# Probability-value products in split fp32r with stacked values, and the probabilities scaled by two per-partition numbers per head on POOL

## The diff under test

The values are split once into a high and a low part, each fp32r, stacked as 128 stationary columns. ACT writes the high part of every piece of transposed probabilities and DVE the low part, both fp32r. PE multiplies each block of stacked values by the high and the low part, for all heads of a unit at once, and for a pair of units (two heads, i of 4 to 7) in one call, so 256 or 512 columns are moved at a time. The output then comes in two halves of the partitions, which ACT copies and DVE adds. The compressed branch is done likewise. The multiplication of 1/sum by the gate leaves DVE; POOL multiplies each head's probabilities by the two numbers in one tensor_scalar each. There are three slots of transposed probabilities instead of two. The residual x comes back from DRAM only once the attention's output has been split. Buffers are moved accordingly (not shown).

```diff
+    act.wait_ge(st.gate_t, 1)
+    act.wait_ge(st.h_ready, KC * 5)
+    act.activation(st.vhl[:, :, :, :, 0:HD].rearrange("p b n g d -> p (b n g) d"),
+                   st.v[:, :, :, :].rearrange("p b n (g d) -> p (b n g) d", d=HD), ACT.Copy).then_inc(st.v_hi, 1)
...
+    dve.wait_ge(st.v_hi, 1)
+    dve.tensor_tensor(st.vhl[:, :, :, :, HD:P].rearrange("p b n g d -> p (b n g) d"),
+                      st.v[:, :, :, :].rearrange("p b n (g d) -> p (b n g) d", d=HD),
+                      st.vhl[:, :, :, :, 0:HD].bitcast(F32).rearrange("p b n g d -> p (b n g) d"),
+                      ALU.subtract).then_inc(st.v_lo, 1)
...
+        n_pairs = 2 if i >= 4 else 1
+        for n in range(0, len(units), n_pairs):
+            pair = units[n:n + n_pairs]
+            if n_pairs == 2 and sum(it[0] in ("u", "su") for it in items) % PT_SLOTS == PT_SLOTS - 1:
+                pair = pair[::-1]
+            for j, unit in enumerate(pair):
+                items += [unit] + between.get(n + j, [])
...
+            for part in range(2):
+                pe.matmul(out[:, h * P:(h + 1) * P], st.vc_p[:, g, h, :], st.pct[:, i, g, part, :],
+                          start=(h == 0 and part == 0), stop=False)
...
+        both = plan.together[it]
+        if it != both[-1]:
+            return
...
+        if it[0] == "u":
+            i, br = it[1], it[3]
+            h = min(x[2] for x in both)
+            g, nb = h // 4, plan.blocks(it)
+            last = plan.last_unit[key] in both
+            slots = [plan.slot(x) for x in sorted(both, key=lambda x: x[2])]
+            nh = len(both) * plan.n_heads(it)
+            for b in range(nb):
+                for part in range(2):
+                    if len(both) == 2:
+                        pt = st.pt[part][:, slots[0]:slots[1] + 1:slots[1] - slots[0], b * P:(b + 1) * P]
+                    else:
+                        pt = st.pt[part][:, slots[0], 0:nh * nb * P].rearrange("p (j k) -> p j k", j=nh)[
+                            :, :, b * P:(b + 1) * P]
+                    ins = pe.matmul(out[:, (h % 4) * P:(h % 4 + nh) * P].rearrange("p (j t) -> p j t", j=nh),
+                                    st.vhl[:, br, plan.first_block(it) + b, g, :], pt, start=False,
+                                    stop=(last and b == nb - 1 and part == 1))
...
+def pt_high(act, copy, st, plan, it):
+
+    if it[0] == "su":
+        return take_sample_piece(act, copy, st, plan, it, 1)
+    pt_slot_free(act, st, plan, plan.unit[it])
     for pc in range(plan.first[it], plan.upto[it]):
-        if pc % 2 != parity:
-            continue
-        eng.wait_ge(st.pt_ready, pc + 1)
-        if un >= 2:
-            eng.wait_ge(st.pv_done, plan.upto[plan.units[un - 2]])
+        act.wait_ge(st.pt_ready, pc + 1)
         a, w = (pc - plan.first[it]) * 512, len(plan.pieces[pc]) * P
-        if it[0] == "su":
-            copy(st.pt[:, un % 2, 0:2 * P], st.acc[:, 4 + parity, 0:2 * P])
-            copy(st.pt[0:8, un % 2, 2 * P:3 * P], st.acc[0:8, 4 + parity, 2 * P:3 * P]).then_inc(st.pt_taken[parity], 1)
-        else:
-            copy(st.pt[:, un % 2, a:a + w], st.acc[:, 4 + parity, 0:w]).then_inc(st.pt_taken[parity], 1)
+        copy(st.pt[0][:, plan.slot(it), a:a + w], st.acc[:, 4 + pc % 2, 0:w]).then_inc(st.pt_hi[pc % 2], 1)
+
+
+def pt_low(dve, st, plan, it):
+
+    if it[0] == "su":
+        return take_sample_piece(dve, dve.tensor_copy, st, plan, it, 0)
+    for pc in range(plan.first[it], plan.upto[it]):
+        dve.wait_ge(st.pt_hi[pc % 2], plan.highs[pc])
+        a, w = (pc - plan.first[it]) * 512, len(plan.pieces[pc]) * P
+        dve.tensor_tensor(st.pt[1][:, plan.slot(it), a:a + w], st.acc[:, 4 + pc % 2, 0:w],
+                          st.pt[0][:, plan.slot(it), a:a + w].bitcast(F32), ALU.subtract).then_inc(
+            st.pt_taken[pc % 2], 1)
...
-        if plan.unit_at(n - 2):
-            take_pieces(act, copy, st, plan, plan.unit_at(n - 2), 1)
...
+                copy(st.osum[HD:P, group % 2, :], st.aux[0:HD, group % 2, :]).then_inc(st.o_half, 1)
...
+        if plan.unit_at(n - 2):
+            pt_high(act, copy, st, plan, plan.unit_at(n - 2))
...
-        pool.wait_ge(st.coef_step, 2 * un + 2)
-        pool.tensor_tensor(p, p, st.coef[:, un % 4, 0:nh].unsqueeze(2).to_broadcast([P, nh, w]), ALU.mult).then_inc(
-            st.p_ready, 1)
+        if it[0] == "su" and it[1:] == (0, 0):
+            pool.wait_ge(st.gs_in, 16 * NH)
+        pool.wait_ge(st.coef_step, un + 1)
+        for j in range(nh):
+            p = st.p[:, un % 3, j * stride:j * stride + w]
+            if it[0] == "u":
+                i, h, br = it[1:]
+                c = 3 * (h + j) + 1 + br
+                gate = st.gates[:, i, c:c + 1]
+            else:
+                s, br = it[1:]
+                gate = st.gs[:, s, 1 + br:2 + br]
+            ins = pool.tensor_scalar(p, p, st.coef[:, un % 4, j:j + 1], gate, ALU.mult, ALU.mult)
+        ins.then_inc(st.p_ready, 1)
...
-        dve.wait_ge(st.coef_step, 2 * un + 1)
-        if it[0] == "u":
-            i, h, br = it[1:]
-            gate = st.gates[:, i, :].rearrange("p (h b) -> p b h", b=3)[:, 1 + br, h:h + nh]
-        else:
-            s, br = it[1:]
-            if s == 0 and br == 0:
-                dve.wait_ge(st.gs_in, 16 * NH)
-            gate = st.gs[:, s, 1 + br:2 + br]
-        dve.tensor_tensor(coef, coef, gate, ALU.mult).then_inc(st.coef_step, 1)
...
+            if kind == "pct" and i < 8:
+                if plan.unit_at(n - 1):
+                    coefficients(plan.unit_at(n - 1))
+                dve.wait_ge(st.pct_hi, i + 1)
+                dve.tensor_tensor(st.pct[:, i, :, 1, :], s[:, 0:512].rearrange("p (g t) -> p g t", g=NKV),
+                                  st.pct[:, i, :, 0, :].bitcast(F32), ALU.subtract).then_inc(free, 1)
...
+            dve.wait_ge(st.o_half, i * NKV + g + 1)
+            low = st.aux[HD:P, group % 2, :].rearrange("p (c e t) -> p e c t", e=2, t=P)
+            high = st.osum[HD:P, group % 2, :].rearrange("p (c e t) -> p e c t", e=2, t=P)
+            for odd in range(2):
+                ins = dve.tensor_tensor(st.ot[HD * odd:HD * odd + HD, i, 2 * g:2 * g + 2, :], low[:, odd],
+                                        high[:, odd], ALU.add)
+            ins.then_inc(st.o_sum, 1)
...
-            take_pieces(dve, dve.tensor_copy, st, plan, plan.unit_at(n - 2), 0)
+            pt_low(dve, st, plan, plan.unit_at(n - 2))
...
+def sp_x_back(sp, st):
+
+    sp.wait_ge(st.h_ready, KC * 6)
     for k in range(KC):
-        if k == 6:
-
-            sp.wait_ge(st.pv_done, plan.upto[plan.first_unit[("p", 7, NKV - 1)]])
         sp.dma_start(st.x[:, k, :], st.x_spill[:, k, :]).then_inc(st.x_back[k], 16)
```

More of the change, by code:

```diff
@@ L177, in dve_split_x, with split_o_act, split_o_dve @@
         ins.then_inc(st.h_ready, 1)
+def split_o_act(act, st):
+    for k in range(KC):
+        act.activation(st.hhi[:, k, 0:TP].rearrange("p (i t) -> p i t", t=P), st.ot[:, :, k, :], ACT.Copy)
+        act.activation(st.hhi[:, k, TP:T], st.o8[:, k, :], ACT.Copy).then_inc(st.h_hi, 1)
+def split_o_dve(dve, st, stage):
+    for k in range(KC):
+        dve.wait_ge(st.h_hi, KC * stage + k + 1)
+        tiles = st.hhi[:, k, 0:TP].bitcast(F32).rearrange("p (i t) -> p i t", t=P)
+        dve.tensor_tensor(st.hlo[:, k, 0:TP].rearrange("p (i t) -> p i t", t=P), st.ot[:, :, k, :], tiles,
+                          ALU.subtract)
+        dve.tensor_tensor(st.hlo[:, k, TP:T], st.o8[:, k, :], st.hhi[:, k, TP:T].bitcast(F32),
+                          ALU.subtract).then_inc(st.h_ready, 1)
 def sums_done(n):
@@ L824 @@
 KC_LOADS, VC_LOADS = 3, 5
+PT_SLOTS = 3
 def heads_at_once(i):
@@ L880, in __init__ @@
         self.group = {g: n for n, g in enumerate(self.groups)}
+        self.highs, n_highs = {}, [0, 0]
+        for it in self.units:
+            for pc in range(self.first[it], self.upto[it]):
+                n_highs[pc % 2] += it[0] == "u"
+                self.highs[pc] = n_highs[pc % 2]
+        self.together, self.call = {}, {}
+        calls = 0
+        for n, it in enumerate(self.units):
+            if it in self.call:
+                continue
+            both = (it,)
+            if it[0] == "u" and it[1] >= 4:
+                both = (it, self.units[n + 1])
+                assert it[1] == both[1][1] and it[3] == both[1][3] and it[2] // 2 == both[1][2] // 2
+            for x in both:
+                self.together[x], self.call[x] = both, calls
+            calls += 1
         self.first_unit = {self.group_key(it): it for it in reversed(self.units)}
@@ L922, in samples_at, with slot @@
         return self.index[("su", NS - 1, 1)] + 6
+    def slot(self, it):
+        return self.unit[it] % PT_SLOTS
     def group_at(self, n):
@@ L937, in out_of_group, with bank_free @@
     if key[0] == "p":
-        return st.aux[:, group % 2, 0:2 * P].rearrange("p (c t) -> p c t", c=2)
+        return st.aux[:, group % 2, :]
```

(115 more changed lines are left out.)

62 lines of the change are left out of this document (30 added, 32 removed).

## The computation

```python
q = rmsnorm(qg[..., :N_HEADS * HEAD_DIM].reshape(B, T, N_HEADS, HEAD_DIM), q_norm)   # 16 heads of 64, 4 key heads
gates = jax.nn.sigmoid(qg[..., N_HEADS * HEAD_DIM:].reshape(B, T, N_HEADS, N_BRANCH))
...
o_c = einsum('bqgrn,bngd->bqgrd', p_c, vc)      # compressed blocks of 32 keys
imp = p_c.sum(axis=3) ...                       # chooses 8 blocks of 64 keys
s_s = einsum('bqgrd,bgqkd->bqgrk', qc, kg) * scale
p_s = masked_softmax(s_s, m_s)                  # chosen blocks
o_s = einsum('bqgrk,bgqkd->bqgrd', p_s, vg)
p_w = masked_softmax(s_w, m_w)                  # window of 512 keys
o_w = einsum('bqgrk,bkgd->bqgrd', p_w, wr[:, :, 1])
return gc[..., 0:1] * o_c + gc[..., 1:2] * o_s + gc[..., 2:3] * o_w
```

## Baseline

| | before |
|---|---|
| time, median of 3 (lowest to highest) | 3307.54 us (3303.72 to 3315.1) |
| the profiled execution's own time, and its span | 3303.47 us, 3301.6 us |
| granted clock of PE, mean | 0.964 |
| PE busy, share of the span | 3131.4 us, 95% |
| DVE busy | 1302.5 us, 39% |
| ACT busy | 780.0 us, 24% |
| POOL busy | 534.3 us, 16% |
| first and last product of probabilities and values (L1089) | 1578.7 us, 2408.2 us |
| first product with the chosen blocks' mask (tile i = 4, L1010) | 1835.8 us |
| passes of products of probabilities and values (L1089), whole program | 2112, 253.6 us |
| samples' products (L1102), inside tile i = 7 | 2239.1 to 2316.8 us |

### One profiled run, no edit

How to read it: one execution, slowest core, us unless ns; L and a number is a source line. 1 busy time by engine, 2 the same in 40 slices (tenths; PEclk the granted TensorE clock), 3 DMA queues, 4 the chain that set the end, 5 groups by cost and what they waited for, 6 DMA issues and landing times.

```text
span 3301.6 us, 49089 instructions
## 1 busy us (share of the span) xinstructions
PE 3131.4 (95%) x20363; PEld 2930.6 (89%) x20363; DVE 1302.5 (39%) x1937; ACT 780.0 (24%) x1455; POOL 534.3 (16%) x348
## 2 busy tenths in 40 slices
PE   7999999999999989989888999999999999999999
PEld 7999999999999989978766777766798999999999
DVE  6234252233333243475355555552434333322332
ACT  3001021111111122332444333332322111111111
POOL 3221400000000050000344434441332000000000
PEclk9999999999999999989789999996999999999999
DMA  3111111111111123200000000002111111111112
GB/s 118 43 41 38 51 39 39 45 44 44 44 44 38 44 78 125 67 30 29 36 1 1 1 1 1 20 1 85 55 51 39 45 45 44 38 44 44 44 38 80
DMA packets 52579, 142.12 MB, mean 43 GB/s; under 512 B 8602, under 2 KB 23834, under 8 KB 50970
## 3 DMA queue, kind: packets, MB, share of 16 engines
q1 hardware_dynamic: 52442, 140.22, 12.5%
HBM read 125.53 MB, written 18.73 MB: 44 GB/s over the span
## 4 chain that ended last, share of the span: by engine, by line
PE 85%; DVE 6%; issue 3%; POOL 3%; ACT 2%; DMA 1%; SPq 0%; ACTq 0%; POOLq 0%; DVEq 0%
PE acc L114 59%; PE acc L515 6%; PE aux L1089 6%; PE acc L1040 3%; PE acc L1005 2%; POOL p L1241 2%; PE acc L1006 2%; PE aux L1102 1%; DVE hlo L175 1%; DVE hidlo L415 1%; DVE r L412 1%; PE aux L1049 1%; PE acc L979 1%; PE acc L980 1%; PE acc L1010 1%
## 5 line engine op out<-in xcount | busy, mean ns | idle before, releaser
L114 PE MATMUL acc<-hhi,whi 128*128 128x364 f32 x2496 | 555.8, 331 | 36.4 <-DVE hlo L175 18.0
L114 PE MATMUL acc<-hlo,whi 128*128 128x364 f32 x2496 | 555.0, 331 | 0.0
L114 PE MATMUL acc<-hhi,wlo 128*128 128x364 f32 x2496 | 554.9, 331 | 0.0
L114 PEld LDWEIGHTS acc<-hhi,whi 128*128 128x128 f32 x2496 | 436.3, 190 | 41.6 <-issue 17.8
L114 PEld LDWEIGHTS acc<-hhi,wlo 128*128 128x128 f32 x2496 | 437.6, 190 | 0.0
L114 PEld LDWEIGHTS acc<-hlo,whi 128*128 128x128 f32 x2496 | 436.4, 190 | 0.0
L96 ACT ACTIVATE whi<-raw 128x1024 fp32r<-128x1024 f32 x168 | 177.2, 1055 | 1007.3 <-PE acc L114 1007.3
L423 DVE TENSOR_TENSOR x<-acc,x 128x1092 f32<-128x1092 f32 x128 | 165.9, 1296 | 477.3 <-PE acc L114 477.3
L1241 POOL TENSOR_TENSOR p<-p,coef 128x640 f32<-128x640 f32 (+5 forms) x192 | 268.3, 1398 | 512.4 <-DVE coef L1411 502.8
L114 PE MATMUL acc<-hidhi,whi 128*128 128x364 f32 x1536 | 343.6, 332 | 6.5 <-DVE hidlo L415 6.5
L114 PE MATMUL acc<-hidlo,whi 128*128 128x364 f32 x1536 | 340.1, 330 | 0.0
(11 more groups left out here) (193 smaller groups left out, 3723.3 us busy)
## 6 DMA issues: line engine op xcount, KB each, us to landing
raw<-in_w_units_dram SPq DMA_DIRECT2D x168, 512.0 KB, 3.2
rraw<-in_w_rows_dram SPq DMA_DIRECT2D x10, 1024.0 KB, 4.8
x<-in_xT_dram SPq DMA_DIRECT2D x8, 546.0 KB, 8.4
x_spill<-x SPq DMA_DIRECT2D x1, 4368.0 KB, 17.3
x<-x_spill SPq DMA_DIRECT2D x8, 546.0 KB, 5.4
out_yT_dram<-x SPq DMA_DIRECT2D x8, 546.0 KB
cc<-in_cmp_pool_dram SPq DMA_DIRECT2D x16, 256.0 KB, 2.7
out_s_win_dram<-in_cache_win_dram SPq DMA_DIRECT2D x1, 3968.0 KB
```

Source lines behind the costliest of these rows:

```text
L114: ins = pe.matmul(st.acc[:, 3 * m_set + n, 0:PIECE], w[:, slot, c:c + P], h[:, k, n * PIECE:(n + 1) * PIECE], start=(k == 0 and n_pass == ...
```

## Measured

The kernel now needs 3.1% more time.

| | before | after |
|---|---|---|
| time, median of 4 (lowest to highest) | 3308.49 us (3303.72 to 3315.1) | 3408.4 us (3405.34 to 3420.21) |
| ratio to before, 95% interval | | 1.0307 (1.0277 to 1.0338) |
| the profiled execution's own time, and its span | 3303.47 us, 3301.6 us | 3420.21 us, 3418.1 us |
| granted clock of PE, mean | 0.964 | 0.937 |
| first chosen-block mask (tile i = 4) | 1835.8 us | 1888.7 us |

The kernel is 100 us slower. The profiled execution after is the slowest of its four, so the two traces differ by 116.5 us, 16 us more than the medians. In them 52.9 us are lost by the first mask of tile 4, another 48.8 us by the last product, and 14.8 us behind it. The loss runs through the whole attention.

What follows compares the result with a forecast made beforehand. PE bounds the attention before; after, a cycle of waits between DVE and ACT was to hide PE's saving. Terms of 15, 20, 8 and 4 us gave 3307.5 + 47 = 3355 us, range 3255 to 3405 us.

Steps and rivals of the forecast that it cites:

- the ring: DVE and ACT waiting on each other in the attention: 3.3 against 3.04 us per 640-key step, some 15 us over tiles 4 to 7.
- all else in their order: Queries split, choice of blocks and halves copied on DVE and ACT, formerly hidden by PE: estimated 20 us more.
- 128 us of product work: Attention products on PE: 254 us before, some 125 us split, so about 128 us leave PE without reaching the end.
- the value split: Splitting the values ahead of the attention: adds some 8 us.
- the late x: Late return of the residual x: adds some 4 us.
- POOL's shorter scaling: POOL's scaling of the probabilities in the attention: claimed to be off the DVE and ACT cycle, with no time counted.
- The way to the other side: More slack in DVE and ACT, PE stays the bound: half to all of 128 us won, near 3230 us; faster 0.25.

## Afterwards

### Why the prediction was right in direction and too small in size

The prediction said 3355 us, 47 us slower, with 3255 to 3405 us as its range. The kernel took 3408.4 us, 100 us slower. The mechanism came as forecast: the saved work of PE didn't shorten the program, because the order of work on DVE and ACT came to bound it. Two terms of the sum failed, by about the same amount: 15 us for the ring between the two engines, which measured 57 to 64 us, and 20 us for all else in their order, of which the output halves alone measured 63 us. One gain that was left out of the sum, 35 us from POOL in the kernel before, hid a part of this.

**The main cause.** The change made DVE and ACT wait for each other twice in each step, and both work in the order of their lists. DVE took the maximum of the scores; ACT then took the exponential, and only behind it copied the high part of the transposed probabilities of two items earlier; DVE waited for that to write the low part, and only behind that took the next maximum. At the end of each group of four heads, ACT's copy of one output half and DVE's addition of the halves stood in the same turn. Moving only the high part ahead of the exponential brought the changed kernel from 3408.4 to 3344.3 us; moving the output halves out of the turn as well brought it to 3280.9 us, faster than the kernel before. No instruction was taken away, so 127 us of the time after were order, not work. Building only the ring into the kernel before, with its old products and schedule, made that kernel 57 us slower (3369.1 against 3312.4 us), though there a rewrite of every piece came with it.

In the trace of after, DVE's low part starts at 2067.79 us and its next maximum at 2068.73 us, though the scores that the maximum reads had been there since about 2067.2 us. The Trainium skill, "PSUM — Partial Sum Buffer", section "Engine vs sequencer instructions", says that the queues of ScalarE, VectorE and GpSimdE are strict FIFO; the trace agrees with it in that 2068.73 us.

**Step: 128 us of product work leave PE and don't reach the end. Right, with the work somewhat less.** The split products of 256 columns started 0.12 us apart at full clock in the trace after (2064.83, 2064.95, 2065.07 us), as forecast from a window of fp32r matmuls. The plain fp32 passes of before were taken at 0.120 us each, which is their busy time divided by their number. At full clock they follow closer:

```profile
2016.26 1.25 PE L1089 MATMUL aux<-pt,v 128*64 128x128 f32 x10
```

Ten passes take 1.25 us, of which the last by itself is 0.27 us (the median of one), so they start (1.25 - 0.27) / 9 = 0.11 us apart, as the median over the whole trace has it too. By that the change took an estimated 2112 x 0.11 - 127 = 105 us off PE at full clock, with 127 us for the 960 products of 256 columns at 0.12 us and the 48 of 512 at twice that. With half of the remaining products left out, the changed kernel took 3395.2 us, 13 us less for some 60 us of work.

**Step: the ring adds some 15 us to the 128 units of tiles 4 to 7. The mechanism was right, but this term failed.** Across the kernel, the ring cost 57 us when it was built into the kernel before, and the changed kernel won 64 us when it was cut. The ring's own time was well estimated: 3.3 us for 640 keys, and the quickest quarter of those steps after took 3.27 us or less. Three things made the term too small. First, its own working gives more: (3.3 - 3.04) x 80 = 21 us for the 80 units of 640 keys alone. Second, the loss was taken as the difference of two undisturbed periods, while the median distance from one maximum to the next rose by 0.35 us for 768 keys and by 0.5 to 0.6 us for the rest. Why it rose by more than the bare ring says is not shown by a run of its own; that a late piece could be caught up before and no longer can in the ring is a guess. Third, it counted nothing for tiles 0 to 3, and there the loss is nearly as large. The profiled executions, divided at three points (the copy of the first queries, the first product with the chosen blocks' mask in tile 4, the last product of probabilities and values), in us:

| kernel | up to the first queries | on to tile 4's first mask | on to the last product | behind it |
|---|---|---|---|---|
| before | 1552.7 | 283.1 | 572.4 | 893.4 |
| after | 1563.1 | 325.6 | 621.2 | 908.2 |
| after, high parts moved ahead of the exponential | 1562.2 | 314.9 | 561.2 | 907.0 |
| after, output halves moved as well | 1560.0 | 291.4 | 518.7 | 908.4 |
| before, with POOL's part alone | 1553.5 | 275.4 | 549.1 | 895.5 |
| before, with the ring built in | 1551.4 | 306.8 | 612.2 | 896.1 |

The change lost 42.5 us in the second column and 48.8 us in the third; the ring built into the kernel before lost 23.7 and 39.8 us of its own. Moving the high parts gave back 10.7 and 60.0 us, moving the output halves 23.5 and 42.5 us more. The traces of before and after differ by 116.5 us and the medians by 100, so the differences between these two rows are some 16 us too large in all.

**Step: what else DVE and ACT do in their order adds 20 us. This term failed by as much as the one before.** It put the copying and adding of output halves, the split of the queries and the choice of blocks into one guess. The output halves alone were worth 63 us (3344.3 to 3280.9 us), once the high parts had been moved. The rows fit this: 0.59 us for the copy and 0.87 us for the two additions lie in the turn in 32 steps, (0.59 + 0.87) x 32 = 47 us before any hand-over, and the changed kernel's DVE waited another 45.8 us in 24 of them.

**Step: the value split adds 8 us, the late x 4 us. The first was nearly right, the second too small.** The split of the values stood bare in the chain of waits, 3.6 us on ACT and 4.4 us on DVE, and the first queries were ready 10.4 us later than before (1563.1 against 1552.7 us). Behind the attention 14.8 us were lost, not 4: the prediction had counted the return of x, but not the third unit of weights behind it in the queue, for which PE's weight loads waited 10.7 us.

**Step: POOL's shorter scaling is off the ring, and so has no term. Off the ring, yes, but not without worth.** Put alone into the kernel before, together with the multiplication that left DVE for it, it brought 35 us (3312.4 to 3277.2 us); the transposes' wait for POOL fell from 61.4 to 42.6 us. What it is worth within the changed kernel no run shows. The changed kernel, which adds the split products with their ring, their halves, the value split and the late x, took 131 us more than the kernel that has POOL's part alone. Put together, the measured parts are 57 to 64 us for the ring, 63 for the halves, 10 for the value split, 15 behind the attention, less 35 for POOL: 110 to 117 us, where 100 us were measured. They come from different kernels and needn't add up exactly.

**The way to the other side.** The prediction named it with 3230 us: PE stays the bound and the saved products are won. It did not happen as the change was made. With both hand-overs moved, the kernel took 3280.9 us, 32 us under before, but no better than the 3277.2 us of POOL's part alone. The table above says where the saved work went. From tile 4's first mask to the last product the kernel with both moves is 30 us shorter than the one with POOL's part alone (518.7 against 549.1 us), so there part of the saved work does reach the end. It is given back elsewhere: 16 us ahead of that mask (291.4 against 275.4 us), 13 us behind the attention, where x comes late, and 6 to 10 us ahead of it, where the values are split. What slows tiles 0 to 3 stays open. Of the estimated 105 us, 105 x 736 / 1056 = 73 us lie in tiles 4 to 7, by their share of the blocks of keys, so there some 40 us are still missing. Which wait holds them isn't shown; the transposes wait for POOL again (110.5 us on the weight loads' side over the whole attention).

**PE's clock.** The mean granted clock fell from 0.964 to 0.937, and between 1560 and 1830 us, in tiles 0 to 3, from 0.85 to 0.75. In the kernel with both moves the mean is 0.955, and it is 0.80 in that stretch. The ring's loss doesn't need a lower clock: built into the kernel before it cost 57 us at 0.962. How much of the 100 us the lower clock adds on top isn't separated by any run.

### What to carry to other kernels

When work leaves the busiest engine by way of two helpers, write down the new cycle through their queues (who waits for whom until the first instruction comes round again), with every copy and addition that lies in it even once in some steps, and compare it with the old step: busy shares of 40% and 26% gave no hint of it here. In an in-order queue, put what is ready first (the older item's copy) and what waits for the other engine last; here two such moves were worth 127 us without changing an instruction. Try the halves of a change one by one: one of these brought 35 us, and the whole still lost 100.

### What the runs showed of the hardware

- POOL's tensor_scalar with two per-partition numbers took 879 ns for 128x640 and 1203 ns for 128x1024, against 1255 and 1894 ns of the tensor_tensor with a broadcast operand. Between the two widths that is (1203 - 879) / 384 = 0.84 ns for an element against (1894 - 1255) / 384 = 1.66 ns. The Trainium skill, "GPSIMD Engine Reference", section "4.1 Engine selection", says that elementwise work with two inputs is about twice as slow on POOL as on VectorE, for which it gives the port that POOL's two reads share and a faster mode of VectorE, and that with one input POOL is roughly at line rate. The trace fits with that in the 0.84 against 1.66 ns, if the broadcast operand is read as a second input although it holds one number per head; no run here tests that by itself.
- Where the granted clock was 1.00, passes of plain fp32 with 128 columns started 0.11 us apart, and fp32r matmuls with 256 columns 0.12 us apart. So the split form (two fp32r products of 256 columns for two heads, 0.24 us, where plain fp32 took four passes, 0.44 us) nearly halves PE's time for these products, even with stacked values.
- A hand-over between DVE and ACT cost little by itself: 0.11 us from the end of the maximum at 2065.21 + 0.96 us to the exponential at 2066.28 us.
